# Trunk projections as one plain fp32 product, with six weight slots and a new order of stages

### What does this kernel compute?

```python
h = rmsnorm(x, norm_mix)
z = h @ w_in            # qm, km, vm, om, gates' inputs, qd, kd, vd, gm, gd
hm = sigmoid(om) * rmsnorm(mlstm(silu(conv(qm, km)), vm, i, f), m_gain)
hd = rmsnorm(diff_attention(qd, kd, vd), d_gain) * (1 - lam_init)
x = x + (sigmoid(gm) * (hm @ w_bm) + sigmoid(gd) * (hd @ w_bd)) @ w_out
q, kv = rmsnorm(x, norm_xattn) @ wq, rmsnorm(mem, norm_mem) @ wkv
x = x + (softmax(q @ k.T) @ v) @ wo
t = rmsnorm(x, norm_ffn)
c = top-4 softmax weights of (t @ w_r + b_r), zero elsewhere
for e in range(32):                       # 12 MB of weights each
    g, u = clamp(t @ w_gu[e] + b_gu[e])
    acc += c[:, e] * (((u + 1) * g * sigmoid(1.702 * g)) @ w_dn[e] + b_dn[e])
out = rmsnorm(x + acc, norm_final)
```

### What does the change do?

Each product of the trunk becomes one plain fp32 product of the unsplit weights and activations; all splits go, and with them the loops on ScalarE, VectorE and GpSimd that made them. The weights use six slots of the ring in place of two, so a load waits for the block six places back. The evacuation of the transposed tiles alternates between VectorE and ScalarE. The warming products behind xT go. `ORDER` is new, the memory tokens are loaded earlier, the small inputs have semaphores of their own, and the first expert blocks are loaded in another order.

```diff
 SLOTS = 9
+TRUNK_SLOTS = 6
+MEM_LOAD_AFTER = 11
...
-    "xT": "dve", "qm": "dve", "km": "dve", "vm": "act", "om": "act", "qd": "act", "kd": "act", "vd": "act",
-    "hmT": "dve", "memT": "dve", "kx": "act", "vx": "act", "gm": "act", "bm": "dve", "hdT": "dve",
-    "gd": "act", "bd": "dve", "out": "dve", "x1T": "dve", "qx": "act", "wo": "dve", "x2T": "dve",
+    "xT": "both", "qm": "dve", "km": "dve", "vm": "act", "om": "act", "qd": "act", "kd": "act", "vd": "act",
+    "hmT": "dve", "memT": "both", "kx": "act", "vx": "act", "gm": "act", "bm": "dve", "hdT": "both",
+    "gd": "act", "bd": "dve", "out": "dve", "x1T": "both", "qx": "act", "wo": "dve", "x2T": "dve",
...
+def evacuator(step, i):
+
+    who = EVACUATES[step]
+    return who if who != "both" else ("dve", "act")[i % 2]
...
-    normx split split vectors xT split split qm split split lambda gates km gates2 split split vm
-    mls split split vm mls split split om mlo mls mlo split split om mls mlo split split qd mlo
-    split split qd mlnorm split split kd hmT split split kd dfs split split dfa vd dft dfs dfa dfo
-    split split vd dft dfs split dfo split dfa gm dft dfs dfa dfo split split gm dft split dfs dfo
-    dfa bm split dft dfs dfa dfo split split bm dft dfs dfa dfo normmem split split gd dft dfs dfa
-    dfo split split gd dft memT split dfo dfnorm split kx hdT split split split kx split split bd
-    split split bd split vx split split out split split out norm1 split split vx x1T split split
-    split qx qx split xas xas xat split xas xao split xat xas xao xat xao xat xao wo norm2 wo x2T
-    norm2 logits x2T logits route
+    normx vectors xT qm lambda gates km gates2 vm mls vm mls om mlo mls om mlo mls qd mlo qd mlo
+    mlnorm kd hmT normmem kd dfs dfa vd dft dfs dfo dfa vd dft dfs dfo dfa gm dft dfs dfo dfa
+    gm memT dft dfs dfo dfa bm dft dfs dfo dfa bm dft dfs dfo dfa gd dft dfs dfo dfa gd dft dfo
+    kx dfnorm kx hdT bd bd vx out out norm1 vx x1T qx qx xas xas xat xas xao xat xas xao xat xao
+    xat xao wo norm2 wo x2T norm2 logits x2T logits route
...
                     small_inputs()
-                    sp.wait_ge(small_in, 16 * N_SMALL)
-                if n >= 2:
-                    wait_split(sp, n - 2)
-                sp.dma_start(ring[:, n % 2, :].rearrange("p (k n) -> p k n", k=KC),
-                             w[:, c:c + BLK].rearrange("(k p) n -> p k n", p=P)).then_inc(w_loaded[n % 2], 16)
-                if (step, k) == ("gd", 1):
-                    block_done(sp, BLOCKS.index(("bm", 1)))
+                if n >= TRUNK_SLOTS:
+                    block_done(sp, n - TRUNK_SLOTS)
+                slot = n % TRUNK_SLOTS
+                sp.dma_start(ring[:, slot, :].rearrange("p (k n) -> p k n", k=KC),
+                             w[:, c:c + BLK].rearrange("(k p) n -> p k n", p=P)).then_inc(w_loaded[slot], 16)
+                if n == MEM_LOAD_AFTER:
+                    sp.wait_ge(ml_scores, M_HEADS)
                     sp.dma_start(nat(MEMN), mem[0].rearrange("(t p) d -> p t d", p=P)).then_inc(mem_in, 16)
...
-            block_done(sp, BLOCKS.index(("vx", 1)))
-            load_block(1, 6, 0)
-            block_done(sp, BLOCKS.index(("qx", 1)))
-            load_block(1, 8, 2)
             sp.wait_ge(df_h, D_HEADS)
             sp.dma_start(fin_gain[:, :],
                          norm_final.rearrange("(l d) -> l d", l=1).to_broadcast([P, D])).then_inc(fin_gain_in, 16)
-            for j in range(EXPERT_BLOCKS):
-                if j < 2:
-                    wait_split(sp, NB - 2 + j)
-                else:
-                    block_done(sp, NB - 2 + (j - 2) // 2)
+            block_done(sp, BLOCKS.index(("bd", 1)))
+            load_block(1, 8, 2)
+            for n in range(NB - TRUNK_SLOTS, NB - 2):
+                block_done(sp, n)
+                j = n % TRUNK_SLOTS
                 load_block(0, j, j)
+                if BLOCKS[n] == ("vx", 1):
+                    load_block(1, 6, 0)
+            for n in range(NB - 2, NB):
+                block_done(sp, n)
+                load_block(0, n % TRUNK_SLOTS, n % TRUNK_SLOTS)
...
-            for n in range(NB - 2, NB):
-                for h in range(2):
-                    pool.wait_ge(hi_made, 2 * n + h + 1)
-                    cols = slice(h * KC * BLK // 2, (h + 1) * KC * BLK // 2)
-                    hi, lo = (halves[:, n % 2, a, cols] for a in range(2))
-                    pool.tensor_tensor(lo, ring[:, n % 2, cols], hi.bitcast(f32), ALU.subtract).then_inc(wo_split, 1)
...
-            def split(n, h):
-
-                if h == 0:
-                    act.wait_ge(w_loaded[n % 2], 16 * (n // 2 + 1))
-                    if n >= 2:
-                        block_done(act, n - 2)
-                cols = slice(h * KC * BLK // 2, (h + 1) * KC * BLK // 2)
-                act.activation(halves[:, n % 2, 0, cols], ring[:, n % 2, cols], ACT.Copy).then_inc(hi_made, 1)
...
-            def upper_half(step):
-
-                for i in range(4):
-                    n = TILE[step, 0] + i
+            def gained(step, k):
+
+                for i in range(tiles_of(step)):
+                    n = TILE[step, k] + i
+                    if evacuator(step, i) != "act":
+                        continue
                     act.wait_ge(tile_ready, n + 1)
-                    if step == "hmT":
-                        wait_job(act, "om", 1)
+                    if step == "xT":
+                        act.wait_ge(vec_cols, 1)
                     for j in range(2):
                         c = 2 * i + j
-                        src, dst = bank[n % 4][:, j * T:(j + 1) * T], fm(HALVED[step][0])[:, c, :]
-                        if step == "hmT":
-                            act.wait_ge(hm_gated, c + 1)
-                            last = act.activation(dst, fm(OM)[:, c, :], ACT.Copy)
-                        else:
-                            v = VCOL["diff_gain"] if step == "hdT" else VCOL[GAIN[step]] + c
-                            last = act.activation(dst, src, ACT.Copy, scale=vec[:, v:v + 1])
-                    last.then_inc(hi_part, 1)
+                        v = VCOL["diff_gain"] if step == "hdT" else VCOL[GAIN[step]] + c
+                        last = act.activation(fm(FEATURE_MAJOR[step])[:, c, :], bank[n % 4][:, j * T:(j + 1) * T], ACT.Copy,
+                                              scale=vec[:, v:v + 1])
+                    last.then_inc(evac["act"], 1)
...
-            def split(n, h):
-
-                dve.wait_ge(hi_made, 2 * n + h + 1)
-                cols = slice(h * KC * BLK // 2, (h + 1) * KC * BLK // 2)
-                dve.tensor_tensor(halves[:, n % 2, 1, cols], ring[:, n % 2, cols],
-                                  halves[:, n % 2, 0, cols].bitcast(f32), ALU.subtract).then_inc(split_made, 1)
-
-            def lower_half(step):
-
-                first = HI_PART.index(step) * 4
-                hi, lo = HALVED[step]
-                for i in range(4):
-                    n = TILE[step, 0] + i
+            def gained(step, k):
+
+                for i in range(tiles_of(step)):
+                    n = TILE[step, k] + i
+                    if evacuator(step, i) != "dve":
+                        continue
                     dve.wait_ge(tile_ready, n + 1)
-                    chunks = [(2 * i + j, bank[n % 4][:, j * T:(j + 1) * T]) for j in range(2)]
+                    src = bank[n % 4][:, :].rearrange("p (c t) -> p c t", t=T)
+                    dst = fm(FEATURE_MAJOR[step])[:, 2 * i:2 * i + 2, :]
                     if step == "hmT":
-
-                        for c, src in chunks:
-                            v = VCOL["mlstm_gain"] + c
-                            dve.scalar_tensor_tensor(fm(OM)[:, c, :], src, vec[:, v:v + 1], fm(OM)[:, c, :], ALU.mult,
-                                                     ALU.mult).then_inc(hm_gated, 1)
-                    dve.wait_ge(hi_part, first + i + 1)
-                    for c, src in chunks:
-                        upper, lower = fm(hi)[:, c, :].bitcast(f32), fm(lo)[:, c, :]
-                        if step == "hmT":
-                            last = dve.tensor_tensor(lower, fm(OM)[:, c, :], upper, ALU.subtract)
-                        else:
-                            v = VCOL["diff_gain"] if step == "hdT" else VCOL[GAIN[step]] + c
-                            last = dve.scalar_tensor_tensor(lower, src, vec[:, v:v + 1], upper, ALU.mult, ALU.subtract)
+                        wait_job(dve, "om", 1)
+                        for j in range(2):
+                            v = VCOL["mlstm_gain"] + 2 * i + j
+                            last = dve.scalar_tensor_tensor(dst[:, j, :], src[:, j, :], vec[:, v:v + 1],
+                                                            fm(OM)[:, 2 * i + j, :], ALU.mult, ALU.mult)
+                    elif step == "hdT":
+                        v = VCOL["diff_gain"]
```

(148 more changed lines are left out.)

9 lines of the change are left out of this document (removed).

### What does the profiler show before the change?

The page is one execution under the profiler, slowest core; times in us unless marked ns, Lnnn a source line. Parts: engine busy times, 40 slices in busy tenths (PEclk is TensorE's granted clock), DMA queues, the critical chain, the costliest instruction groups (busy, mean ns, idle before and its releaser), DMA issues.

```text
span 1448.4 us, 18509 instructions
## 1 busy us (share of the span) xinstructions
PE 1386.3 (96%) x7752; PEld 802.5 (55%) x7752; DVE 419.3 (29%) x769; ACT 337.7 (23%) x521; POOL 33.4 (2%) x59
## 2 busy tenths in 40 slices
PE   8899999999969999999999999999999999999996
PEld 7799899998947444444444444444444433343432
DVE  6644655656353111111111111111111111111112
ACT  4565476744431100010001000100001000010001
POOL 1000000000140000000000000000000000000000
PEclk9899999999988999999999999999999999999998
DMA  7234435356555699999999999999999999999994
GB/s 271 92 142 175 163 132 187 132 174 232 190 185 230 271 409 410 409 410 410 410 410 410 409 410 410 409 410 410 409 410 410 410 409 410 410 409 410 410 409 185
DMA packets 136095, 470.65 MB, mean 325 GB/s; under 512 B 5847, under 2 KB 6064, under 8 KB 136016
## 3 DMA queue, kind: packets, MB, share of 16 engines
q1 hardware_dynamic: 134750, 469.51, 82.8%
q0 software_dynamic: 96, 0.39, 0.1%
q10 hardware_dynamic: 1202, 0.08, 0.1%
HBM read 468.92 MB, written 1.05 MB: 324 GB/s over the span
## 4 chain that ended last, share of the span: by engine, by line
PE 48%; SPq 41%; DVE 4%; ACT 2%; DMA 2%; issue 2%; ACTq 0%; DVEq 0%
SPq L368 41%; PE bank L1141 21%; PE bank L1371 10%; PE bank L1400 5%; PE bank L1335 3%; DMA ring<-in_w_gu 2%; PE bank L1410 1%; PE bank L1379 1%; PE bank L1180 1%; DVE halves L747 1%; ACT halves L532 1%; DMA ring<-in_w_in 1%; DVE stat L1002 0%; PE bank L1392 0%; DVE work L1007 0%
## 5 line engine op out<-in xcount | busy, mean ns | idle before, releaser
L1371 PE MATMUL bank<-ring,mat 128*64 128x512 f32 x2048 | 456.3, 596 | 14.0 <-DMA ring<-in_w_gu 14.0
L1371 PEld LDWEIGHTS bank<-ring,mat 128*64 128x64 f32 x2048 | 143.5, 137 | 317.4 <-issue 286.5
L1141 PE MATMUL bank<-hi,halves 128*128 128x256 f32 x1280 | 234.6, 284 | 2.8 <-DVE lo L771 1.7
L1400 PE MATMUL bank<-ring,work_t 128*64 128x512 f32 x1024 | 226.8, 595 | 0.0
L1141 PEld LDWEIGHTS bank<-hi,halves 128*128 128x128 f32 x1280 | 201.1, 192 | 4.1 <-DVE lo L771 2.8
L1141 PE MATMUL bank<-lo,halves 128*128 128x256 f32 x640 | 181.0, 283 | 0.0
L696 ACT ACTIVATE work<-work 128x512 f32<-128x512 f32 x32 | 20.1, 629 | 560.7 <-DVE work L1055 560.7
L747 DVE TENSOR_TENSOR halves<-ring,halves 128x2048 fp32r<-128x2048 f32 x56 | 126.3, 2289 | 57.7 <-ACT halves L532 57.7
L1400 PEld LDWEIGHTS bank<-ring,work_t 128*64 128x64 f32 x1024 | 70.7, 137 | 130.1 <-issue 127.9
L1335 PEld LDWEIGHTS bank<-mat,mat 128*128 128x128 f32 x1056 | 125.5, 192 | 26.4 <-issue 26.4
L1335 PE MATMUL bank<-mat,mat 128*128 128x64 f32 x1056 | 131.8, 273 | 0.0
(11 more groups left out here) (227 smaller groups left out, 820.2 us busy)
## 6 DMA issues: line engine op xcount, KB each, us to landing
ring<-in_w_gu SPq DMA_DIRECT2D x128, 2048.0 KB, 23.5
ring<-in_w_dn SPq DMA_DIRECT2D x64, 2048.0 KB, 23.5
ring<-in_w_in SPq DMA_DIRECT2D x16, 2048.0 KB, 7.7
ring<-in_wkv_x SPq DMA_DIRECT2D x4, 2048.0 KB, 8.8
ring<-in_w_branch_m SPq DMA_DIRECT2D x2, 2048.0 KB, 7.8
ring<-in_w_branch_d SPq DMA_DIRECT2D x2, 2048.0 KB, 8.5
ring<-in_w_out SPq DMA_DIRECT2D x2, 2048.0 KB, 7.7
ring<-in_wq_x SPq DMA_DIRECT2D x2, 2048.0 KB, 8.6
```

The source lines that it names most:

```text
L1141: last = pe.matmul(out, still(a, kk), moving(b, kk), start=kk + a + b == 0, stop=kk == KC - 1 and a == 1)
L1371: last = pe.matmul(dst[half * CAP:(half + 1) * CAP, :], xg[:, 4 * h + kk, :], ring[:, slots[j], kk * D + half * HALF:kk * D + (half + 1) * ...
L1400: last = pe.matmul(tbank[half * CAP:(half + 1) * CAP, :], work_t[:, c * P + h * CAP:c * P + (h + 1) * CAP], ring[:, slots[4 + h], c * D + ...
```

### What were the times without the change?

| | before |
|---|---|
| median of 3 runs | 1450.69 us (1444.81 to 1452.02) |
| the profiled execution | span 1448.4 us |
| TensorE busy | 1386.3 us (96%) |
| VectorE, ScalarE busy | 419.3 us, 337.7 us |
| first expert's product | 481 us |
| chain that ended last | TensorE 48%, DMA queue (SPq) 41% |

### Did it help?

Run time went up by 3.1%.

The changed kernel takes 1495.71 us (median of 4 runs, 1492.31 to 1499.5) against 1450.16 us before: a ratio of 1.0312, 95% interval 1.0284 to 1.0339. It is 45.6 us slower. The profiled execution has a span of 1490.2 us, 41.8 us more than the 1448.4 us before. The executions of the changed kernel spread over 7 us and the profiled one was the shortest of the four, so the profiled pair, to which all windows and tables here belong, shows 4 us less than the medians.

What follows compares the result with a forecast made beforehand. TensorE was taken to set the pace in the trunk: 73 us more for thirty blocks, less 13 us given back, makes 60 us more and a forecast of 1511 us, range 1494 to 1528 us.

Steps and rivals of the forecast that it cites:

- the time given back: Start, cross-attention and gates stages: 13 us come back against the 73 us of longer blocks, leaving 60 us.
- a block would take 13.8 us: Trunk: a block of plain fp32 products takes 13.8 us; thirty take 414 us, 73 us more than before.
- 216 ns per record of 256 columns: Trunk blocks: 64 records of 256 columns at 0.216 us each make 13.8 us.
- the expert stage: After the trunk: the ring is already full before the first expert, so the end moves with the trunk's.
- more slots: Weight ring: more slots help only loads that nobody waits for; no size given.
- The cross-attention stage: Cross-attention: VectorE and GpSimd stop making lower halves, so part of TensorE's idle time, 7 us, comes back.
- The start: Start of the kernel: the eight warming products behind xT go, giving back 3.8 us.
- The gates stage: Gates stage: it idles 5 of 11 us, and some 2 us come back.
- The way to a faster kernel: Whole trunk: without splits, gaps and clock losses close, giving some 80 us instead of 13, about 1443 us; faster: chance 0.03.

### Why the kernel got slower, and where the prediction was off

The main cause is the form of the product. One plain fp32 product of 256 columns took 13.81 us / 32 = 432 ns of TensorE, and the three fp32r products in its place took 3 x 121 = 363 ns; for 512 columns it was 13.74 / 16 = 859 ns against 3 x 227 = 681 ns. Outside the start, the gates and the cross-attention stages TensorE was nearly full in the trunk, so 30 blocks of 13.8 us instead of 11.6 and 10.9 lie on the path nearly one for one. Both directions were run. In the old kernel, with all else left as it was, one fp32 product cost 67.5 us (1518.02 us). In the new kernel, three fp32r products with the splits still absent took 73.6 us off (1422.08 us), 28 us under the kernel before; it is a measure of time only, as its trunk multiplies constants.

The four times also price the rest of the change (splits, slots, order and start together): 22 us with one fp32 product (1518.02 to 1495.71 us) and 28 us with three fp32r products (1450 to 1422 us). The new order, the alternating evacuation and the start were not run one by one.

The Trainium skill's page "FP8 and Floating Point Precision" (section "TensorE Precision Notes") says that a true fp32 product takes four passes through the array. By that count it loses to three fp32r products if each of these is one pass. The 859 and 227 ns of this case, a ratio of 3.8, come near it; with 256 columns the ratio is 3.6.

The prediction was 1511 us, from 1494 to 1528, and slower with a chance of 0.95. The measured 1495.7 us lies at the lower edge of that range. The cost was right, and nearly all of the 15 us by which the forecast was off is one term, the time given back. Point by point:

- It said that a block would take 13.8 us and thirty of them 73 us more than before. Measured: 13.8 us, and 72.5 us more in the two timelines. Right. But the 216 ns per record of 256 columns that it used stands in none of the rows it cited, which gave 239 ns (at a granted clock of 0.95 from 16.8 to 20.6 us, not at the full one as it said) and 219 ns. With 219 ns it would have been 14.0 us a block, 79 us more and 1517 us in all. The kernel after measured 13.81 us / 64 = 216 ns.
- It said that the expert stage would move with the trunk and not soften the loss, since the ring is full before the first expert. It is 967.9 us long after and 967.4 before. Right.
- It said that more slots would help only loads that nobody waits for. With loads two blocks ahead, and the memory tokens' load kept at its time, the kernel took 1494.87 us. Right for the weights. It had not seen that the memory tokens' load hangs on the same queue: with that load late as well the kernel took 1513.18 us.
- It took 13 us as given back, and this term was mis-sized: 31 us came back in the profile; 3 of these are only the difference to the sum of the blocks, and the old kernel with one fp32 product shows 4 such. The cross-attention stage was put at 7 us and gave 14.9. The mechanism named there was partly right, but the lower halves of VectorE and of GpSimd were taken together as work that goes away. With GpSimd's alone cut, in the old kernel, the stage fell from 36.3 to 23.2 us and the kernel took 1433.91 us. Those operations held VectorE's small softmax steps for up to 3.6 us each, and the clock of the stage, in which TensorE then idled for 13.5 of 36.3 us, was 0.81 in the mean; without them it was 1.00.
- The start was put at 3.8 us, for the eight warming products that go, and gave 8.6. The mechanism was incomplete. The splits of the first weights and of x ended at 20.64 us and the warming products at 20.60 us, so taking out the warming products alone would have left the path through the splits. TensorE's 4.0 us wait for the small inputs went as well.
- The stretch between wo and the first expert gave 4.4 us and was not in the sum. Before, it ran at a clock of 0.72 for 8 us and of 0.50 for 9 us; after, at 1.00 for 9.5 us and at 0.87 for the rest. In the old kernel with one fp32 product it took 22.8 us with every split still made (22.7 us in the kernel after), so the gain does not need the splits to go; why the clock was low in just that place before was not settled.
- The gates stage was given 2 us and gave none. In the kernel before, 6.4 us of splits lay on the path there, and these went. In their place TensorE waited 5.5 us for the spread gate weights: a copy of 0.19 us, whose input had landed at 13.7 us, stood behind the convolution of qm on VectorE until 31.3 us. The prediction had not followed the new order on VectorE.
- The way to a faster kernel that it named, some 80 us given back through the whole trunk, did not come, though the cross-attention stage did gain time and clock as it said. From the first trunk product to the cross-attention the kernel after took 438.5 us, and the old kernel with one fp32 product and all splits 437.9 us. Outside the gates stage the splits on VectorE and ScalarE were already hidden behind TensorE's blocks there.

### What carries over to other kernels?

On an engine that is full, compare forms of a product by the spacing of their records in a long run at the full clock, not by how many instructions they are: here one plain fp32 product cost more than three fp32r products, and the splits of VectorE and ScalarE that it saved were on the path only at the start, in the gates stage and in the cross-attention stage. Before you pay on the full engine to relieve the others, look for the one helper that really holds the path; cutting GpSimd's four subtractions was worth 16.6 us in the old kernel by itself (a measure of time only, as most of the lower half of the wo weights was then not made). When an order is changed, look at each engine's own queue for a tiny step that another engine waits for: a copy of 0.19 us in the wrong place cost 5.5 us here. When a queue's look-ahead is cut, check every load that is queued behind a numbered one, not only the weights.

### What did the runs show of the hardware?

- A VectorE `tensor_scalar` on two elements per partition took 3.59 us instead of 0.17 us when it started within a GpSimd subtraction, and ended with it. A reduction (0.69 us) and a reciprocal (0.17 us) of VectorE within such subtractions were not held. A GpSimd memset of 1.8 us did the same in the kernel after: the two-element operation took 1.19 us there, from 462.83 us, and the memset ended at 464.00 us.

```profile
462.83 1.19 DVE L944 TENSOR_SCALAR stat<-stat 128x2 f32<-128x2 f32 x1
```

```profile
462.19 1.81 POOL L449 MEMSET mat<- 128x2048 f32 x1 [456.64 <-PE bank L1199]
```

- Cutting 17 us of work (33.4 to 16.1 us busy) on GpSimd, an engine that is 2% busy, took 16.6 us off the kernel; the cross-attention stage fell from 36.3 to 23.2 us, and its clock rose from 0.81 to 1.00.
- One plain fp32 product took 432 ns for 256 columns and 859 ns for 512, against 121 and 227 ns for an fp32r product, all at a granted clock of 1.00.
